# Moving the weights' low-part subtraction from VectorE to GpSimd in a streaming encoder layer

## The chip, the cores and the metric

One NeuronCore of a Trainium2 chip runs the whole program. The metric is the device time of one execution in microseconds, the median of three runs. The engines are TensorE (PE in the profile; its weight loads are PEld), VectorE (DVE), ScalarE (ACT), GpSimd (POOL) and the sync engine (SP), which here only starts DMAs. Each engine works through its own list of instructions in order and waits at semaphores that the others raise; an instruction that waits holds up all that stand behind it on its engine.

## What is computed

One layer over a prompt of 2048 frames and, with its own caches, 64 frames of a running stream, in fp32:

```python
h = rmsnorm(x, g_mix)                      # x: (T, 1024)
a, gate, q, k, v = split(h @ w_in)         # 512 | 512 | 8x64 | 8x64 | 8x64
u = a * sigmoid(gate)
c = silu(layernorm(causal_dwconv(u_ext, w_dw) + b_dw)) @ w_pw      # width 31
q, k = rmsnorm per head
beta = sigmoid(q.k / 8);  A[t,s] = beta[t,s] * prod_{s<j<t} (1 - beta[t,j])
x = x + concat(c, A @ v) @ w_out
x = x + relu(rmsnorm(x, g_ff) @ w_ff1)^2 @ w_ff2                   # 1024 -> 4096 -> 1024
```

Outputs are y, the new keys, values and conv states of both streams.

## The kernel before

**Three products for one.** Every fp32 operand of a large matmul is held as two parts in TensorE's faster fp32 format (fp32r): hi is the operand rounded to it, and lo = operand - hi. A product is the sum of hi*hi, lo*hi and hi*lo (L1941 to L1943, L2006 to L2008, L2195 to L2197, L2291 to L2293).

**Weights.** The weights are cut into 94 slabs of 128 x 1024 fp32. A ring `w_s` of 8 places in SBUF holds the slabs in the order of their use (`W`). At its first use a slab comes raw from the input into the second half of its place; then ScalarE casts it into the first half (L1187, the hi part, `hi_done`), and a subtraction in place makes the lo part in the second half (L1561, `lo_done`). SP stores the finished pair to a scratch in HBM (L722), and later uses load it from there ready made (L717). So the 94 subtractions all stand in the first third of the program.

**When a split is made.** A table `TICK` gives every step of the program a due time, and `load_tick(n)` and `split_tick(n)` the due time of slab n's load and cast. Each engine that takes part calls `splits_until(t)` at the head of its steps: it issues all splits whose tick is at most t. So the ticks fix only places in the engine's list; the time itself comes from the semaphores. ScalarE goes by `split_tick`, VectorE by `low_tick`, a tick later:

```python
def low_tick(n):
    return max(min(load_tick(n) + SPLIT_LAG + 1.0, use_of(n)[0] - 1.5), split_tick(n))
```

**Stages.** The prompt is worked off in four chunks of 512 frames. For chunk 0: `ag(0)` (conv values and gates, 8 slabs, 0 to 75 us), `kvq(0)` (keys, values, queries, 12 slabs, to 180 us), `front()` (92 slots: LayerNorm and pointwise projection of chunk 0, attention of chunk 0, and ag and kvq of chunk 1 in between, to 425 us; 2 slabs, and near its end the first 8 of the out projection), `out(0)` (the out projection, to 471 us), and `window(0)` (feed-forward of chunk 0 in 128 slots of eight groups of 16, from 471 us; 64 slabs). Into `window(0)`'s slots 39 to 115 the attention of chunk 1 is woven, about one piece a slot.

**One attention piece** (128 queries by up to 512 keys): TensorE scores (L2136), VectorE mask (L1787), ScalarE stay and beta (L1407, L1408), VectorE running product of stay (the scan, L1799), GpSimd beta times the product (L1133), and three steps later TensorE turns the result (L2144), ScalarE and VectorE split it (L1419, L1809), and TensorE multiplies it with the values.

**GpSimd's other work** before the change: the two small steps of each RMSNorm's inverse root (`norm_rstd`, L1061 and L1064), gain and inverse root of keys and queries (`kq_gain` L1081, `kq_rstd` L1091 and L1094), and one step of the LayerNorm (L1122). VectorE also does the depthwise conv, one instruction a tap (L1601), the residual additions (L1866, L1889), the norms' scaling (L1577) and all other low parts (L1586, L1662, L1667, L1871).

## Time and profile before

| | |
|---|---|
| Median of 3 runs | 2926.41 us (2919.83 to 2929.04) |
| The profiled execution | 2919.83 us, its span 2918.0 us |
| TensorE busy | 2732.9 us, 94% |
| VectorE busy | 1643.4 us, 56% |
| ScalarE busy | 1084.9 us, 37% |
| GpSimd busy | 514.0 us, 18% |
| Mean granted TensorE clock | 0.981 |

The span is the time from the first instruction to the last; the rest of the execution's time, 1.8 us, lies around it. A busy engine in this table executes an instruction or is held in one. Slices of the page (73 us each) show where the engines are full: TensorE stands at 7 to 9 tenths in the first six slices and at 9 nearly everywhere after, VectorE at 8 tenths in its second slice, GpSimd never above 3. In the rows further down, a timeline row gives start, duration, engine, source line, operation, output and inputs with their shapes, how many like instructions it merges, and in brackets the idle time before it with what ended it.

### The profile page before, as it was taken

Reading aid. Unit: us, or ns where it says so; the run is one execution under the profiler, and the core shown is the slowest. Engines: PE = TensorE matmul, PEld = TensorE weight load, DVE = VectorE, ACT = ScalarE, POOL = GpSimd, SP = SyncE. Lnnn points to the kernel's source line nnn. Section 1 sums busy time; section 2 is a strip of 40 time slices with the busy share of each in tenths; the row PEclk is TensorE's granted clock in tenths of the full one; section 3 lists DMA queues with packets and bytes.
Section 4 is the critical chain, followed back from the end, with each engine's and each line's share of the span. In section 5 each row is a group of like instructions: output and inputs, shape, how many; then the busy total and the mean of one; then the engine's idle time right before and its main releaser. Section 6 shows DMA issues by size and latency. Waiting matters only on the chain. (4 is left out here: it accounts for less than half of the span.)

```text
span 2918.0 us, 37403 instructions
## 1 busy us (share of the span) xinstructions
PE 2732.9 (94%) x13936; PEld 2274.5 (78%) x13936; DVE 1643.4 (56%) x2551; ACT 1084.9 (37%) x2177; POOL 514.0 (18%) x528
## 2 busy tenths in 40 slices
PE   7788789999999999999999998899999999999999
PEld 6666667788887777788888786677788787898887
DVE  5887776667772567366664367535777742212122
ACT  4323523456552122355552212244666631221211
POOL 1322320012220021022221022002333310000000
PEclk9999999999999999999999999999999999999999
DMA  8596597777768557565555646654355356443532
GB/s 296 214 307 221 172 340 263 276 272 265 279 231 345 210 202 264 183 223 184 176 181 205 244 146 206 216 212 161 123 185 182 134 181 247 157 186 119 199 147 91
DMA packets 262047, 616.19 MB, mean 211 GB/s; under 512 B 23217, under 2 KB 159409, under 8 KB 213741
## 3 DMA queue, kind: packets, MB, share of 16 engines
q1 hardware_dynamic: 261869, 613.80, 58.7%
q8 instruction: 114, 1.87, 0.2%
q14 instruction: 64, 0.52, 0.1%
HBM read 444.79 MB, written 168.94 MB: 210 GB/s over the span
## 5 line engine op out<-in xcount | busy, mean ns | idle before, releaser
L1941 PE MATMUL ps<-h2T_hi,w_s 128*128 128x512 f32 (+1 forms) x1280 | 465.3, 364 | 7.4 <-DMA w_s<-w_scratch 3.2
L1133 POOL TENSOR_TENSOR beta<-beta,stay 128x512 f32<-128x512 f32 (+3 forms) x328 | 311.7, 950 | 908.1 <-DVE stay L1799 907.9
L1942 PE MATMUL ps<-h2T_lo,w_s 128*128 128x512 f32 (+1 forms) x1280 | 453.9, 355 | 0.0
L1943 PE MATMUL ps<-h2T_hi,w_s 128*128 128x512 f32 (+1 forms) x1280 | 453.5, 354 | 0.0
L2195 PE MATMUL ps<-w_s,hid_hi 128*128 128x512 f32 (+1 forms) x1088 | 434.5, 399 | 7.5 <-DVE hid_lo L1871 7.5
L2196 PE MATMUL ps<-w_s,hid_lo 128*128 128x512 f32 (+1 forms) x1088 | 425.7, 391 | 0.0
L2197 PE MATMUL ps<-w_s,hid_hi 128*128 128x512 f32 (+1 forms) x1088 | 425.3, 391 | 0.0
L1871 DVE TENSOR_TENSOR hid_lo<-ps,hid_hi 128x512 fp32r<-128x512 f32 (+1 forms) x160 | 95.7, 598 | 462.9 <-ACT hid_hi L1489 462.9
L1407 ACT ACTIVATE stay<-ps 128x512 f32<-128x512 f32 (+3 forms) x328 | 173.4, 529 | 421.8 <-DVE ps L1787 221.5
L1866 DVE TENSOR_TENSOR resid<-ps,resid 128x512 f32<-128x512 f32 x256 | 174.4, 687 | 241.6 <-PE ps L2197 241.2
L1482 ACT ACTIVATE ps<-ps 128x512 f32<-128x512 f32 (+1 forms) x160 | 81.7, 511 | 531.7 <-PE ps L1943 531.4
L1941 PEld LDWEIGHTS ps<-h2T_hi,w_s 128*128 128x128 f32 x1280 | 242.6, 190 | 39.8 <-DMA w_s<-w_scratch 3.4
L1601 DVE SCALAR_TENSOR_TENSOR cacc<-uT,vecs,cacc 128x512 f32<-128x512 f32 (+1 forms) x360 | 267.3, 798 | 1.5
L1943 PEld LDWEIGHTS ps<-h2T_hi,w_s 128*128 128x128 f32 x1280 | 242.5, 189 | 32.7
L1942 PEld LDWEIGHTS ps<-h2T_lo,w_s 128*128 128x128 f32 x1280 | 243.0, 190 | 28.0 <-issue 1.0
L1799 DVE TENSOR_TENSOR_SCAN stay<-stay,stay,ones 128x512 f32<-128x512 f32 x192 | 244.6, 1274 | 0.0
L2195 PEld LDWEIGHTS ps<-w_s,hid_hi 128*128 128x128 f32 (+1 forms) x1088 | 201.7, 185 | 52.4 <-DVE hid_lo L1871 8.5
L2197 PEld LDWEIGHTS ps<-w_s,hid_hi 128*128 128x128 f32 (+1 forms) x1088 | 201.5, 185 | 48.2
L2196 PEld LDWEIGHTS ps<-w_s,hid_lo 128*128 128x128 f32 (+1 forms) x1088 | 202.0, 186 | 42.7 <-issue 0.5
L2144 PE MATMUL ps<-ident,beta 128*128 128x128 f32 (+1 forms) x1104 | 175.9, 274 | 33.7 <-DVE aT_lo L1809 32.8
L1809 DVE TENSOR_TENSOR aT_lo<-ps,aT_hi 128x512 fp32r<-128x512 f32 (+3 forms) x328 | 189.7, 579 | 13.3 <-ACT aT_hi L1419 8.2
L2144 PEld LDWEIGHTS ps<-ident,beta 128*128 128x128 f32 (+1 forms) x1104 | 131.8, 140 | 76.7 <-issue 50.6
(196 smaller groups left out, 4815.1 us busy)
## 6 DMA issues: line engine op xcount, KB each, us to landing
w_s<-w_scratch SPq DMA_DIRECT2D x282, 1024.0 KB, 7.8
w_scratch<-w_s SPq DMA_DIRECT2D x94, 1024.0 KB, 8.5
w_raw<-in_w_ff SPq DMA_DIRECT2D x64, 512.0 KB, 5.5
a_k<-k_scratch SPq DMA_DIRECT2D x80, 256.0 KB, 3.9
a_v<-v_scratch SPq DMA_DIRECT2D x80, 256.0 KB, 4.0
a_q<-q_scratch SPq DMA_DIRECT2D x64, 256.0 KB, 4.7
w_raw<-in_w_in SPq DMA_DIRECT2D x20, 512.0 KB, 7.4
mix_scratch<-ohl SPq DMA_DIRECT2D x66, 128.0 KB, 2.8
```

Source lines behind the costliest of these rows:

```text
L1133: nc.gpsimd.tensor_tensor(v[0:q.r, 0:n], v[0:q.r, 0:n], stay[q.z % 3][0:q.r, 1:n + 1], ALU.mult).then_inc(s_a, 1)
L1601: nc.vector.scalar_tensor_tensor(out=acc, in0=uT[:, k, tap:tap + wd], scalar=vecs[:, k, tap:tap + 1], in1=acc, op0=ALU.mult, op1=ALU.add). ...
L1799: nc.vector.tensor_tensor_scan(v[0:q.r, 0:q.n][:, ::-1], v[0:q.r, 0:q.n][:, ::-1], ones[0:q.r, 0:1].to_broadcast([q.r, q.n]), init, ALU.mu ...
L1809: ins = nc.vector.tensor_tensor(aT_lo[:, o, 0:full, q.t * P:q.t * P + q.r], bank[:, 0:full * q.r].rearrange("p (a b) -> p a b", a=full), a ...
L1866: nc.vector.tensor_tensor(v, ps[0:r, ff_bank(c, e, 4 * ns + ev), :], v, ALU.add).then_inc(f2_add, 1)
L1941: nc.tensor.matmul(out, w[0], x[0], start=start, stop=False)
L1942: nc.tensor.matmul(out, w[0], x[1], start=False, stop=False)
L1943: return nc.tensor.matmul(out, w[1], x[0], start=False, stop=stop)
L2144: ins = nc.tensor.transpose(ps[0:w, T_BANK + q.z % 2, b * q.r:(b + 1) * q.r], beta[q.z % 4][0:q.r, b * P:b * P + w], ident[0:q.r, 0:q.r])
L2195: nc.tensor.matmul(o, hid_hi[x][:, k, q0:q0 + r], wh[:, c0:c0 + BANK], start=k == 0, stop=False)
L2196: nc.tensor.matmul(o, hid_lo[x][:, k, q0:q0 + r], wh[:, c0:c0 + BANK], start=False, stop=False)
L2197: ins = nc.tensor.matmul(o, hid_hi[x][:, k, q0:q0 + r], wl[:, c0:c0 + BANK], start=False, stop=k == 3)
```

## The change

The subtraction that makes the low part of a slab is issued by GpSimd instead of VectorE. `splits_until` goes from VectorE's list to GpSimd's with all of its calls, at the head of the same steps; it goes by `split_tick` there, and `low_tick` is dropped. In `ag(0)` GpSimd's four `norm_rstd` now stand at the steps 4 to 7, each ahead of that step's splits; in `out` the splits stand ahead of the second-half norms.

```diff
-def low_tick(n):
-    return max(min(load_tick(n) + SPLIT_LAG + 1.0, use_of(n)[0] - 1.5), split_tick(n))
...
         @block.gpsimd
         def _(pool):
+            at = {"split": 0}
+
+            def splits_until(t):
+                while at["split"] < len(FIRST_ORDER) and split_tick(FIRST_ORDER[at["split"]]) <= t:
+                    n = FIRST_ORDER[at["split"]]
+                    pool.wait_ge(hi_done, FIRST[n] + 1)
+                    nc.gpsimd.tensor_tensor(w_s[:, n % RING, SLAB:2 * SLAB], w_raw[:, n % RING, SLAB:2 * SLAB],
+                                            w_s[:, n % RING, 0:SLAB].bitcast(F32), ALU.subtract).then_inc(lo_done, 1)
+                    at["split"] += 1
...
             def ag(c):
-                for i in range(4 if c == 0 else 0):
-                    norm_rstd(0, 1, i)
+                for a in range(8):
+                    if c == 0 and a >= 4:
+                        norm_rstd(0, 1, a - 4)
+                    splits_until(TICK["ag", c, a] + 2)
...
             def window(c):
                 for s in range(window_slots(c)):
+                    splits_until(TICK["win", c, s] + 2)
...
                 for i in range(nt):
+                    splits_until(TICK["out", c, nt + i] + 2)
                     norm_rstd(1, c, i)
...
         @block.vector
         def _(dve):
-            at = {"split": 0}
-
-            def splits_until(t):
-                while at["split"] < len(FIRST_ORDER) and low_tick(FIRST_ORDER[at["split"]]) <= t:
...
```

The calls in `kvq` and `front` move in the same way, at the head of each step. What this does to the order of the instructions, in two places:

GpSimd in `window(0)`, slot 82 (of 128), in the attention of chunk 1; `beta_136<-beta_136,stay_139` with 512 columns is the product of the piece whose rows of the trace stand at 770 us. Before:

```order
L1133 TENSOR_TENSOR beta_134<-beta_134,stay_137 128x511
L1133 TENSOR_TENSOR beta_135<-beta_135,stay_138 128x512
L1133 TENSOR_TENSOR beta_136<-beta_136,stay_139 128x512
L1133 TENSOR_TENSOR beta_133<-beta_133,stay_137 128x127
L1133 TENSOR_TENSOR beta_134<-beta_134,stay_138 128x255
```

And after the change (its line 1143 is line 1133 of before, and 1057 is the moved subtraction):

```order
L1143 TENSOR_TENSOR beta_134<-beta_134,stay_137 128x511
L1143 TENSOR_TENSOR beta_135<-beta_135,stay_138 128x512
L1057 TENSOR_TENSOR w_s<-w_raw,w_s 128x1024 x4
L1143 TENSOR_TENSOR beta_136<-beta_136,stay_139 128x512
L1143 TENSOR_TENSOR beta_133<-beta_133,stay_137 128x127
L1057 TENSOR_TENSOR w_s<-w_raw,w_s 128x1024
L1143 TENSOR_TENSOR beta_134<-beta_134,stay_138 128x255
```

Four subtractions now stand ahead of a piece's product. The four second-matrix slabs of a group have one tick, so they come as a block; the first-matrix slabs come one at a time. On VectorE the block stood behind that piece's scan (L1799), a step later.

GpSimd in `front()`, slots 68 to 72, around 390 us; `hrs` is the inverse root of the key and query norms, `raw_kq` takes the gain. Before:

```order
L1133 TENSOR_TENSOR beta_136<-beta_136,stay_138 128x511
L1081 TENSOR_TENSOR raw_kq<-raw_kq,gq 128x512
L1091 TENSOR_SCALAR hrs<-hss 128x8
L1094 TENSOR_TENSOR hrs<-hrs,neghalf 128x8
L1081 TENSOR_TENSOR raw_kq<-raw_kq,gq 128x512
```

After:

```order
L1143 TENSOR_TENSOR beta_136<-beta_136,stay_138 128x511
L1089 TENSOR_TENSOR raw_kq<-raw_kq,gq 128x512
L1057 TENSOR_TENSOR w_s<-w_raw,w_s 128x1024 x4
L1099 TENSOR_SCALAR hrs<-hss 128x8
L1102 TENSOR_TENSOR hrs<-hrs,neghalf 128x8
L1089 TENSOR_TENSOR raw_kq<-raw_kq,gq 128x512
```

Here the block of four stands between a query tile's gain and its inverse root.

## Rows read from the trace of the kernel before

**Rows 1.** Stretches by stage: stretch, length, busy us per engine, granted clock, DMA share, GB/s.
```profile
0.00:180.00 180.00, 136.57 (x610) 112.22 (x611) 136.43 (x180) 66.63 (x105) 55.57 (x50) 0.96 0.76 271
...
471.00:900.00 429.00, 423.02 (x2054) 349.64 (x2055) 294.23 (x439) 220.63 (x399) 62.48 (x68) 0.99 0.71 259
```

**Rows 2.** The moved subtraction, L1561: count, ns min/median/max; then who waited (us, times).
```profile
L1561 DVE TENSOR_TENSOR w_s<-w_raw,w_s x94: 1204/1218/1958, 26.0 to 892.7; 128x1024 fp32r<-128x1024 f32 x94
...
  PE ps L1941: 3.1, 2
...
  PE ps L2006: 2.6, 1
```

**Rows 3.** TensorE's waits, 0 to 180 us: who, for whom, us in total, times, longest.
```profile
PE ps L1961 <- DVE hT_second_lo L1586: 13.4, 3, 8.0
```

**Rows 4.** GpSimd's groups by shape: count, then busy us, mean ns of one.
```profile
L1133 POOL TENSOR_TENSOR beta<-beta,stay 128x512 f32<-128x512 f32 x192 | 210.0, 1094 | 414.2 <-DVE stay L1799 414.2
...
L1133 POOL TENSOR_TENSOR beta<-beta,stay 128x127 f32<-128x127 f32 x32 | 13.1, 410 | 214.5 <-DVE stay L1799 214.5
```

**Rows 5.** Timeline, 61 to 72 us, VectorE: start us, us, engine, line, operation.
```profile
61.36 6.05 DVE L1601 SCALAR_TENSOR_TENSOR cacc<-uT,vecs,cacc 128x512 f32<-128x512 f32 x9
67.33 3.49 DVE L1561 TENSOR_TENSOR w_s<-w_raw,w_s 128x1024 fp32r<-128x1024 f32 x3
70.73 0.69 DVE L1621 TENSOR_TENSOR uT<-ps,sgate 128x512 f32<-128x512 f32 x1
```

**Rows 6.** Timeline, 64 to 72 us, GpSimd.
```profile
64.88 6.00 POOL L1061 TENSOR_SCALAR rstd<-ssum 128x1 f32<-128x1 f32 x1 [3.39 <-ACT squares L1208]
```

**Rows 7.** Timeline, 386 to 404 us, VectorE, at the out projection's first slabs.
```profile
392.43 4.62 DVE L1561 TENSOR_TENSOR w_s<-w_raw,w_s 128x1024 fp32r<-128x1024 f32 x4
396.97 2.41 DVE L1601 SCALAR_TENSOR_TENSOR cacc_second<-uT,vecs,cacc_second 128x512 f32<-128x512 f32 x2
399.31 0.68 DVE L1685 TENSOR_TENSOR kn<-raw_kq,hrs 128x512 f32<-128x512 f32 x1
```

**Rows 8.** Timeline, the same stretch, GpSimd.
```profile
391.32 2.02 POOL L1094 TENSOR_TENSOR hrs<-hrs,neghalf 128x8 f32<-128x8 f32 x1
```

**Rows 9.** Timeline, the same stretch, TensorE; in brackets the idle time before.
```profile
403.31 1.09 PE L2018 MATMUL ps<-ident,packed 128*128 128x128 f32 x4 [13.23 <-DVE packed L1662]
```

**Rows 10.** Timeline, 452 to 470 us, VectorE, before the first feed-forward window.
```profile
453.78 4.62 DVE L1561 TENSOR_TENSOR w_s<-w_raw,w_s 128x1024 fp32r<-128x1024 f32 x4
458.32 0.68 DVE L1889 TENSOR_TENSOR resid<-ps,resid 128x512 f32<-128x512 f32 x1
...
461.90 1.28 DVE L1577 SCALAR_TENSOR_TENSOR xn<-resid,rstd,g_row 128x1024 f32<-128x1024 f32 x1
```

**Rows 11.** Timeline, 452 to 462 us, GpSimd.
```profile
460.55 0.55 POOL L1064 TENSOR_TENSOR rstd<-rstd,neghalf 128x1 f32<-128x1 f32 x1
```

**Rows 12.** Timeline, 765 to 783 us, ScalarE, in the feed-forward window.
```profile
768.47 3.90 ACT L1187 CAST w_s<-w_raw 128x1024 fp32r<-128x1024 f32 x4
```

**Rows 13.** Timeline, the same stretch, VectorE.
```profile
768.76 1.27 DVE L1799 TENSOR_TENSOR_SCAN stay<-stay,stay,ones 128x512 f32<-128x512 f32 x1
...
770.60 5.11 DVE L1561 TENSOR_TENSOR w_s<-w_raw,w_s 128x1024 fp32r<-128x1024 f32 x4
```

**Rows 14.** Timeline, the same stretch, TensorE: the transposes of that piece.
```profile
776.98 0.60 PE L2144 MATMUL ps<-ident,beta 128*128 128x128 f32 x4
```

**Rows 15.** Two like places, at 640 and 828 us: ScalarE's casts, TensorE's transposes.
```profile
642.99 3.91 ACT L1187 CAST w_s<-w_raw 128x1024 fp32r<-128x1024 f32 x4
...
651.60 0.38 PE L2144 MATMUL ps<-ident,beta 128*128 128x128 f32 x2
...
829.83 3.90 ACT L1187 CAST w_s<-w_raw 128x1024 fp32r<-128x1024 f32 x4
...
838.81 0.63 PE L2144 MATMUL ps<-ident,beta 128*128 128x128 f32 x4
```

**Rows 16.** A short stretch after one TensorE wait: busy us, granted clock.
```profile
134.90:138.30 3.40, 2.72 (x11) 2.52 (x12) 3.40 (x6) 3.40 (x6) 0.00 (x0) 0.50 0.77 224
```

More of the change, by code:

```diff
@@ L1098, in kvq @@
                 for s in range(len(kvq_events(c))):
+                    splits_until(TICK["kvq", c, s] + 2)
                     kq_gain(c, s)
@@ L1103, in front @@
                 for t in range(FRONT):
+                    splits_until(TICK["win", -1, t] + 2)
                     for n, step in ln_step(0, t):
@@ L1147, in out @@
                     norm_rstd(0, c + 1, i)
+                    splits_until(TICK["out", c, min(i, 2 * nt - 1)] + 2)
                 for i in range(nt):
+                    splits_until(TICK["out", c, nt + i] + 2)
                     norm_rstd(1, c, i)
@@ L1554, in _ @@
         def _(dve):
-            at = {"split": 0}
-            def splits_until(t):
-                while at["split"] < len(FIRST_ORDER) and low_tick(FIRST_ORDER[at["split"]]) <= t:
-                    n = FIRST_ORDER[at["split"]]
-                    dve.wait_ge(hi_done, FIRST[n] + 1)
-                    nc.vector.tensor_tensor(w_s[:, n % RING, SLAB:2 * SLAB], w_raw[:, n % RING, SLAB:2 * SLAB],
-                                            w_s[:, n % RING, 0:SLAB].bitcast(F32), ALU.subtract).then_inc(lo_done, 1)
-                    at["split"] += 1
             def norm_scale(which, c, i):
@@ L1630, in ag @@
                 for m in range(CB):
-                    splits_until(TICK["ag", c, 2 * m] + 2)
                     for s in range(ns):
                         gated(c, m, s, (2 * m * ns + s) % 4)
-                    splits_until(TICK["ag", c, 2 * m + 1] + 2)
                     if m < CB - 1:
@@ L1693, in kvq @@
                 for s in range(n + 1):
-                    splits_until(TICK["kvq", c, min(s, n - 1)] + 2)
                     if s < n:
@@ L1708, in front @@
                 for t in range(FRONT):
-                    splits_until(TICK["win", -1, t] + 2)
                     if t < ln0(0):
@@ L1841, in window @@
                 for s in range(window_slots(c)):
-                    splits_until(TICK["win", c, s] + 2)
                     e, pos = s // se, s % se
@@ L1893, in out @@
                         norm_scale(0, c + 1, i)
-                    splits_until(TICK["out", c, min(i, 2 * nt - 1)] + 2)
                     if i < nt:
@@ L1899, in out @@
                 for i in range(nt):
-                    splits_until(TICK["out", c, nt + i] + 2)
                     add(1, i)
@@ L1913, in _ @@
                 norm_lo(0, 0, i)
-            splits_until(0.0)
             dve.wait_ge(ck_hi, 1)
```

## The prediction

> **What bounds the kernel now.** I read the busy times by stage first, then who waits for the moved instruction, then the timelines of the places where TensorE stands idle near it. TensorE is the bound: in the feed-forward window of chunk 0 it is busy 423.02 of 429 us, with VectorE at 294.23 and GpSimd at 62.48 [rows 1]. There an instruction taken off VectorE gives back nearly nothing, since TensorE's idle time in that whole stretch is 6 us. Only the first 180 us are loose: TensorE 136.57 of 180, VectorE 136.43, much of it in one unbroken run [rows 1]. The 94 moved subtractions stand between 26.0 and 892.7 us; a median one takes 1.218 us, 94 x 1.218 = 114 us of VectorE's time, and TensorE waited for them directly only 3.1 + 2.6 = 5.7 us [rows 2]. So the change can win at most what hangs on VectorE's order near a TensorE gap, and can lose wherever GpSimd's list, so far light, is in time only by a few us.
>
> **The new price of one.** GpSimd does the same kind of operation, two fp32 tensors of SBUF into SBUF, on 512 columns in 1.094 us and on 127 in 0.410 [rows 4]. That is 0.684 us for 385 columns, 1.78 ns a column, so 1024 columns take 1.094 + 512 x 0.00178 = 2.0 us. The output type differs (fp32r); no row of GpSimd shows it. Bounds: no less than 1.2, VectorE's own time, and up to 2.4, were the new output type to cost as much again as a whole small instruction (0.41); I take 2.0, from the rows most like it. All 94: 188 us on GpSimd instead of 114 on VectorE.
>
> The page "GPSIMD Engine Reference" of the Trainium skill (§ Performance versus the Vector engine) gives 4497 ns for a two-input fp32 addition of 2048 columns, and calls the time-shared read port the floor. By it, estimated, 1024 columns would be 2.25 us; this trace's rows are faster than the page's figure, 1.78 ns a column against 2.2, so I stay at the rows. With 2.25 each block of four would be 1 us later and the sum some 4 us higher.
>
> **The two engines hold each other up.** At 64.88 us GpSimd starts a step on 128 x 1 values that takes 6.00 us [rows 6]. All this time VectorE runs conv taps and subtractions back to back, both with two inputs in SBUF; the step ends at 70.88, just as VectorE begins L1621, which reads PSUM [rows 5]. It also goes the other way: at 396.97 two taps take 2.41 us where nine take 6.05 elsewhere, that is 1.34 for two [rows 5, 7]; the 1.1 us more is GpSimd's gain step. So a moved subtraction is not freed time on VectorE: when VectorE wants two SBUF inputs, it waits up to 2.0 us for what it used to do in 1.2.
>
> The page "SBUF — State Buffer" of the Trainium skill (§ Who interferes with whom) says that a VectorE instruction with two SBUF inputs contends with a GpSimd one that reads SBUF, and that the first to start keeps the other out for its whole length. By that rule, the trace agrees (the 6.00 us). The page on trace analysis in the skill ("Perfetto Trace Analysis", § Optimizing Scalar/DVE Operations) warns that moving work between these two engines might not help for this reason.
>
> **Stage by stage.** Everything below is time that TensorE gains or loses.
>
> *0 to 180 us (20 subtractions).* Off VectorE come 20 x 1.2 = 24 us. What could go: the direct waits, 5.7 us, and of the 13.4 us at which TensorE waits for the turned norms of chunk 1 (longest 8.0) [rows 3], which stand in VectorE's list behind the subtractions, perhaps half; at best 12 us. Against it: GpSimd has 20 x 2.0 = 40 us more here, and gain and inverse root of the keys, for which VectorE's own norm waits, now queue behind them. VectorE's runs of taps can hold a subtraction back 6 us as in rows 6, and the last key slab already came too late by 2.6 us. At worst three such delays show halfway: 8 us. I take 0, between -12 and +8.
>
> *Around 390 us (block of 4).* VectorE's 4.62 us of subtractions stand directly in the chain to the longest TensorE wait, 13.23 us, by way of L1685 at 399.31 [rows 7, 9]. They go; but L1685 needs the inverse root, whose second step now ends at 391.32 + 2.02 = 393.3 [rows 8], and this now stands behind 4 x 2.0 = 8 us of the block. It comes then at 401 or a little later, if VectorE's taps get in between: I take +1, between -4.5 (all of the 4.62 comes back) and +4.
>
> *Before the window, 453 us (block of 4).* The 4.62 us at 453.78 hold back the residual addition at 458.32 [rows 10], from which a serial chain leads to the window's first matmul. They go, 3 us or so of the addition's delay. But the block now stands ahead of the inverse root of the third tile, which before ended at 460.55 + 0.55 = 461.1 [rows 11]: from about 453.8, when VectorE's scaling lets go, 8.0 us of block end at 461.8, and 0.8 us later the root is there, at 462.6. The scaling that waits for it began at 461.90 [rows 10]. So +0.7, rounded to +1, between -3 and +3.
>
> *In the window, attention slots.* At slot 82 ScalarE's four casts start at 768.47 and take 3.90 us, so the first is done at 769.5 [rows 12]. GpSimd's block of four runs from there to 777.5, then the piece's product, 1.09 us [rows 4], to 778.6. TensorE turned this piece at 776.98 [rows 14], so it waits 1.6 us. The two like places: 642.99 + 1.0 + 8.0 + 0.64 (255 columns, between the two rows 4) = 652.6 against 651.60, 1.0 late; 829.83 + 1.0 + 8.0 + 1.09 = 839.9 against 838.81, 1.1 late [rows 15]. That is 3.7 us. In 8 us VectorE wants about one scan, 1.27 us [rows 13], which reads two SBUF inputs, and when it gets in between, the block is 1.3 us longer: 3.7 + 3 x 1.3 = 7.6 us. Three more places of the same pattern (slots 42 and 66 and the tail) are milder: together 2 us, an estimate. So +10, between +3 (the product is late only where the sum says so, and a part of it is made up) and +18 (2.4 us each: 1.6 us more a block, and two scans). The single subtractions of the first-matrix slabs, 2 us each, are hidden: at slot 82 the scan ended at 770.03 and the product by 771.1, 5.9 us ahead of its turn [rows 4, 13, 14]. What VectorE gives back here: at most the 6 us of idle time in rows 1, I take -2.
>
> *The clock.* At 134.9 us, where TensorE waits for a short while, the granted clock stands at 0.50 for 3.4 us [rows 16]: the lower of its two levels, 1.2 GHz, at which TensorE does half the work, so 1.7 us are lost. If two of the five new waits do the same: +3, between 0 and +8.
>
> Sum: 0 + 1 + 1 + 10 - 2 + 3 = +13 us. The profiled execution took 2919.83 us, its span 2918.0; with the change 2933. It is the fastest of the three runs; on their median, 2926.41, which is what is compared, 2939 us.
>
> **Rivals.**
> *The relief cancels the delay.* VectorE is the later engine in the first 180 us, and a subtraction that no longer stands behind its taps can start right at its cast. If GpSimd wins its turns there, -8 there and -2 at 453 us stand against +10 in the window: 2926 us. For it: rows 3. Against: rows 6.
> *Faster.* One mechanism, at 390 us and in the first 180: VectorE's list is what decides, and GpSimd gets SBUF at each boundary between VectorE's instructions: -12, -4.5, -3, and in the window only the plain +3.7 with -2: -18, 2909 us. It decides if a subtraction costs under 1.6 us, so that a block ends before the product or root behind it is wanted. Against: rows 4, a straight line through shapes.
> *Starvation.* GpSimd loses every boundary while VectorE runs taps, as for 6.00 us in rows 6; slabs come late in the first two projections, TensorE waits, and the clock falls: +8, +4, +3, +15, +3: +33 us, 2959 us.
>
> **How the numbers follow.** The forecast has 0.54, with a range of its own of 2932 to 2948 us; cancelling 0.22; faster 0.09; starvation 0.15. About 0.3%, 9 us, is what a measurement of this kernel can tell from no change: below 2917.6 is faster, above 2935.2 slower. Faster takes the 0.09, less a little, 0.08. Within 0.3%: the 0.22 of the cancelling and 0.08 of the forecast's lower edge, 0.30. Slower: 0.46 + 0.15 and the remainder, 0.62. The range 2921 to 2956 leaves out most of the faster case and half of starvation.
>
> **What would show it.** Right: the subtraction on GpSimd at a median of 2.0 us or a little more, with a tail of 3 us and above in the first 160 us; in the window, TensorE waits at L2144 behind GpSimd's products at some five places, most 16 slots apart, each 1 to 3 us, each behind a block of four; VectorE's busy time down by less than 114 us, as its scans and taps lengthen; around 390 us a TensorE wait of still 12 to 15 us. Wrong: a subtraction of 1.6 us or less; no wait behind a product in the window; the 8.0 us wait near 104 us gone.

## The result and the profile after

The changed kernel takes 2975.92 us (2970.78 to 2979.04), the kernel before, in runs beside it, 2925.1 us (2919.83 to 2929.04). The ratio is 1.0175, with a 95% interval of 1.016 to 1.0191: 50.8 us slower, where the forecast was 13. The direction was right and the size was not; the time is above the range of 2921 to 2956. The profiled execution took 2970.43 us, its span 2968.6, at a mean granted clock of 0.971 (before: 0.981).

The groups of the changed kernel by shape show where VectorE's time went (count, then busy us and mean ns of one):

```profile
L1057 POOL TENSOR_TENSOR w_s<-w_raw,w_s 128x1024 fp32r<-128x1024 f32 x94 | 243.5, 2612 | 243.8 <-ACT w_s L1200 243.8
L1604 DVE SCALAR_TENSOR_TENSOR cacc<-uT,vecs,cacc 128x512 f32<-128x512 f32 x240 | 194.5, 866 | 1.1
L1604 DVE SCALAR_TENSOR_TENSOR cacc_second<-uT,vecs,cacc_second 128x512 f32<-128x512 f32 x120 | 132.8, 1147 | 0.6
```

The same two groups of conv taps in the kernel before:

```profile
L1601 DVE SCALAR_TENSOR_TENSOR cacc<-uT,vecs,cacc 128x512 f32<-128x512 f32 x240 | 170.6, 767 | 1.0
L1601 DVE SCALAR_TENSOR_TENSOR cacc_second<-uT,vecs,cacc_second 128x512 f32<-128x512 f32 x120 | 89.2, 783 | 0.6
```

A subtraction takes 2.61 us, not 2.0. VectorE lost some 115 us of subtractions and got 24 + 44 us of longer taps in exchange. The 192 longest scans (L1798) took 10.7 us more (mean 1329 ns against 1274), the shorter ones together some 11 us, and the low part of the attention output (L1820) 8 us. Its busy time fell only from 1643.4 to 1638.2 us.

TensorE's waits in the changed kernel (for whom; us in total, times, longest), with the rows that are new or longer:

```profile
PE ps L2013 <- DVE packed L1663: 22.7, 2, 16.9
PE ps L2139 <- POOL beta L1143: 17.1, 5, 4.5
PE ps L1956 <- DVE hT_second_lo L1589: 14.7, 3, 9.4
PE ps L2190 <- DVE hid_lo L1869: 12.0, 2, 6.2
PE ps L1956 <- DVE uT L1624: 6.5, 1, 6.5
PE ps L2090 <- DVE cacc_second L1604: 3.8, 4, 1.6
```

The second row is the one forecast: five waits behind a beta product. Before, L2144 had none on GpSimd. The third was 13.4 us [rows 3], the first 13.2, the fourth 7.5, the sixth 1.6, and the fifth wasn't there. Two of these rows mix new waits with old ones. Of the fourth, 6.2 us lie at 1920 us, where the kernel before has its 7.5 too; new are 5.78 us at 522 us. Of the first, 5.7 us lie at 176 us; there the kernel before had a wait of 5.75 us at a neighbouring matmul, put down to ScalarE (kqT), of which 3.5 are left.

To see where the end moved, I set the two traces' matmuls side by side by their number in TensorE's list, which is the same in both. How much later the same matmul starts, changed kernel against before: 0.9 us earlier at 33 us of the trace before and 4.1 earlier at 83, 6.6 later at 104, 13.7 at 387, 17.4 at 403, 19.3 at 468, 34.5 at 600, 54.5 at 846, and 50.6 at the end. One caution: of ten kernels of the experiments in which VectorE and GpSimd work in the front just as before, the traces are 6 to 12 us behind the one trace of before at 387 us as well, and within 0.6 us of it at 104. What adds up between the two is the scatter of single executions (the one trace of before is the fastest of its kernel's four runs), so the front as a whole is judged by medians below, and the steps behind 387 us by the alignment: +3.7 and +1.9 for the two blocks ahead of the window, +15.2 for the early window (468 to 600; all of it has come by 541), +20.0 from there to the end of attention. Behind it nothing is added.

### The profile page after: what moved, and what is told of

It reads as the page before. It is cut to its first block and busy times, and to the rows that moved or that the text cites. A ratio compares the mean times of both kernels' runs of the same rounds, so it can differ in the third digit from the quotient of the medians.

```text
span 2968.6 us, 37403 instructions
## 1 busy us (share of the span) xinstructions
PE 2754.2 (93%) x13936; PEld 2290.0 (77%) x13936; DVE 1638.2 (55%) x2457; ACT 1084.7 (37%) x2177; POOL 758.1 (26%) x622
## 5 line engine op out<-in xcount | busy, mean ns | idle before, releaser
L1143 POOL TENSOR_TENSOR beta<-beta,stay 128x512 f32<-128x512 f32 (+3 forms) x328 | 325.2, 994 | 728.4 <-DVE stay L1798 728.3
L1057 POOL TENSOR_TENSOR w_s<-w_raw,w_s 128x1024 fp32r<-128x1024 f32 x94 | 243.5, 2612 | 243.8 <-ACT w_s L1200 243.8
L1604 DVE SCALAR_TENSOR_TENSOR cacc<-uT,vecs,cacc 128x512 f32<-128x512 f32 (+1 forms) x360 | 290.0, 861 | 1.6
L1798 DVE TENSOR_TENSOR_SCAN stay<-stay,stay,ones 128x512 f32<-128x512 f32 x192 | 255.3, 1329 | 0.0
```

The costliest lines, as they stand in the source:

```text
L1057: nc.gpsimd.tensor_tensor(w_s[:, n % RING, SLAB:2 * SLAB], w_raw[:, n % RING, SLAB:2 * SLAB], w_s[:, n % RING, 0:SLAB].bitcast(F32), ALU.s ...
L1143: nc.gpsimd.tensor_tensor(v[0:q.r, 0:n], v[0:q.r, 0:n], stay[q.z % 3][0:q.r, 1:n + 1], ALU.mult).then_inc(s_a, 1)
L1604: nc.vector.scalar_tensor_tensor(out=acc, in0=uT[:, k, tap:tap + wd], scalar=vecs[:, k, tap:tap + 1], in1=acc, op0=ALU.mult, op1=ALU.add). ...
L1798: nc.vector.tensor_tensor_scan(v[0:q.r, 0:q.n][:, ::-1], v[0:q.r, 0:q.n][:, ::-1], ones[0:q.r, 0:1].to_broadcast([q.r, q.n]), init, ALU.mu ...
```

## The experiments

Two causes stand against each other. **L**, the lock: a subtraction of GpSimd keeps VectorE's operations with two SBUF inputs out for its whole length. **Q**, the queue: what stands behind the subtractions in GpSimd's own list comes late. K is a price of the fp32r output. "us on before" is the difference of the medians in runs on the same chip.

### One part of the change at a time

Three kernels give only a part of the subtractions to GpSimd, by their number in the order of first use; VectorE keeps the rest. Where the work changes hands, the next engine first waits for the other's last low part (a line not shown):

```diff
+def moved(x):
+    return x < 20             # in the others: 34 <= x < 54;  x >= 54
...
                     n = FIRST_ORDER[at["split"]]
+                    if not moved(at["split"]):          # on VectorE: if moved(...)
+                        at["split"] += 1
+                        continue
```

> GpSimd makes only the first 20 low parts (those used up to 180 us), VectorE the other 74 as before. Theory L (the two engines exclude each other at SBUF, and a VectorE instruction with two SBUF inputs waits out a whole GpSimd subtraction of 2.5 us): the loss stays in this stage and is what the changed kernel had lost by 180 us, +8 to +11 us over before, and the front's attention is as before. Rival Q (only the order of GpSimd's list costs, products and roots behind blocks): these 20 stand mostly singly, so +3 us or less. Rival K (what is lost early is only the lower granted clock after TensorE's waits and is regained): within 3 us of before.

Measured: 2936.11 us, ratio 1.0041 [1.0028, 1.0055], +12.4 us on before. The 6.5 us wait on uT is there, at the same matmul.

> GpSimd makes only the 20 low parts of slabs 34 to 53 (feed-forward window, slots 3 to 36, where VectorE still runs conv taps of chunk 1 and no attention product stands in GpSimd's list). Theory L: VectorE's taps wait for whole subtractions, the low parts of the hidden layer come late behind them: +10 to +15 us over before. Rival Q: nothing of GpSimd's list is wanted there, so 0 to +2 us. Rival R (the wait of the changed kernel near 520 us is an after-effect of its lateness in the earlier stages): 0 to +2 us as well.

Measured: 2942.18 us, 1.006 [1.0044, 1.0077], +18.4 us. In the kernel before, GpSimd does nothing at all from 471 to 540 us and only four LayerNorm steps up to 600, so no product, gain or root can come late there: this is L by itself, in a stretch to which the forecast had given nothing.

> GpSimd makes only the 40 low parts of slabs 54 to 93 (feed-forward window, attention slots). Both L and Q expect a loss here; by the alignment of the two traces +17 to +22 us over before. Of it, Q alone (products behind a block of four at 2.35 to 2.5 us each) accounts for five waits of 1 to 4.5 us, some 12 to 17 us, with the clock's share +3 to +5. Rival A (the stages' losses are not additive, since a loss early changes where blocks fall): p_first20, p_taps and p_att together miss the changed kernel's 50 us by over 12 us.

Measured: 2950.18 us, 1.0089 [1.0065, 1.0114], +26.4 us, with the same five waits, 17.1 us, as the whole change. All three came out somewhat above the range expected from L or from the alignment (by 1, 3 and 4 us), which their intervals allow.

The three add up to 57 us, against 50.8 for all 94, and the two blocks between them (3.7 and 1.9 by the alignment) aren't in the three; with them it is 63. The intervals of the three ratios reach some 4, 5 and 7 us to either side, that of the whole 5. The 12 us too many are at the edge of what this scatter allows, so that the parts just add up is neither shown nor excluded.

### The order in GpSimd's list

All 94 on GpSimd, but behind the slot's other work in the front and the window:

```diff
             def window(c):
                 for s in range(window_slots(c)):
-                    splits_until(TICK["win", c, s] + 2)
                     if c + 1 < NC:
...
                             att(c + 1, step)
+                    splits_until(TICK["win", c, s] + 2)
```

> The changed kernel, all 94 low parts on GpSimd, but in the front and in the window a slot's subtractions are issued behind that slot's attention product, gain and inverse root instead of ahead of them. Theory Q: most of the waits behind products go, -12 to -20 us against the changed kernel, about 2958 us. Theory L: the blocks hold the port as long as before, VectorE's scans and taps are as late, and the next slot's product stands behind the block: -0 to -6 us, 2970 us or more.

Measured: 2963.57 us, 1.0129 [1.0113, 1.0146], +39.8 us: 11 us of the 50.8 come back, at the lower edge of what Q expected. The waits behind a product shrink from 17.1 to 3.4 us; those on uT and hid_lo stay. By the alignment the attention slots now cost 8.2 us instead of 20.0, and TensorE reaches 468 us 23.5 us late instead of 19.3: this order helps in the attention slots and not in the front.

### The lock, in the early window

The changed kernel's VectorE and GpSimd there, in the timeline from 500 us on (start, length, engine, line; xN merges like instructions):

```profile
501.63 9.18 DVE L1604 SCALAR_TENSOR_TENSOR cacc_second<-uT,vecs,cacc_second 128x512 f32<-128x512 f32 x4
510.73 0.68 DVE L1869 TENSOR_TENSOR hid_lo<-ps,hid_hi 128x512 fp32r<-128x512 f32 x1
511.33 10.60 DVE L1604 SCALAR_TENSOR_TENSOR cacc_second<-uT,vecs,cacc_second 128x512 f32<-128x512 f32 x4
521.86 0.68 DVE L1869 TENSOR_TENSOR hid_lo<-ps,hid_hi 128x512 fp32r<-128x512 f32 x1
522.46 2.72 DVE L1604 SCALAR_TENSOR_TENSOR cacc_second<-uT,vecs,cacc_second 128x512 f32<-128x512 f32 x4
...
502.01 19.37 POOL L1057 TENSOR_TENSOR w_s<-w_raw,w_s 128x1024 fp32r<-128x1024 f32 x7 [16.80 <-ACT w_s L1200]
```

Seven subtractions run for 19.37 us, 2.77 each. Beside them four taps take 10.60 us, 2.65 each; beside none, four take 2.72. Each tap waits out one subtraction. With two SBUF inputs it can't start while GpSimd reads, and hid_lo, which reads PSUM, takes its usual 0.68 but stands in line behind the four taps. TensorE waits 5.78 us for the second hid_lo:

```profile
522.59 0.79 PE L2190 MATMUL ps<-w_s,hid_hi 128*128 128x512 f32 x1 [5.78 <-DVE hid_lo L1869]
```

Behind this wait the granted clock is 0.50 from 522 to 527 us, and by the alignment both together cost 7.7 us. Another 6.9 us come at 562 to 575 us, where TensorE takes up the last taps' results (cacc_second, four short waits, at a granted clock of 0.63 from 561 to 575), as the taps themselves end late. Of the held-up taps the Trainium skill says the same ("SBUF — State Buffer", § Who interferes with whom): an exclusion for the length of an instruction, and none against a GpSimd instruction that only writes. The first half agrees with these rows, the second is what the next three kernels try.

The first gives the same 20 to GpSimd in four pieces; the others leave all subtractions to VectorE and put something else in their 20 places:

```diff
+                    for q in range(0, SLAB, SLAB // 4):   # 4 x 256 columns
+                        e = nc.gpsimd.tensor_tensor(... SLAB + q:SLAB + q + SLAB // 4 ...)
+                    e.then_inc(lo_done, 1)
...
+                        pool.wait_ge(hi_done, FIRST[n] + 1)
+                        for _ in range(8):                # fills only; with reads: 4 x
+                            nc.gpsimd.memset(spare[:], 1.0)   # tensor_tensor(spare, spare, spare, mult)
```

> The same 20 slabs of the early window as in the kernel that moves only these (2942.18 us, +18.4 on the kernel before), but each subtraction is four GpSimd instructions of 256 columns instead of one of 1024. Theory L (a GpSimd instruction that reads SBUF keeps VectorE's fp32 taps out until it ends, so a tap waits out a whole 2.5 us instruction): a tap now waits for at most a quarter, some 0.65 us, so the taps' excess and with it the loss shrink to a third or less, and the gain on the kernel that moves these in one piece is 8 to 14 us; the price is that each subtraction takes longer on the clock (over 3 us from first piece to last), since taps get in between pieces. Theory Q (what the loss comes from is the place of the subtraction in GpSimd's list and its late result): the same work in the same place, four instruction starts more, so +18 to +22 on the kernel before. A third reading, that both engines only share the port in time and the sum of the work is what counts, gives the same as before, +18, whatever the pieces.

Measured: 2927.88 us, 1.0006 [0.9996, 1.0017], +1.8 us.

> VectorE keeps all 94 subtractions, as in the kernel before. At the 20 places of the early window GpSimd instead fills a spare 256-column tile eight times (writes only, about 2.4 us a place by the 0.2 us of a 128-column fill), whose content nobody uses. Theory L, where it is reading that keeps VectorE out: no change, 0 to +3 us on the kernel before, and taps of the usual 0.77 us. Theory Q: GpSimd's list is as late as in the kernel that moves the 20 subtractions, and what hangs on its convolution products and rms roots is as late, +10 to +18.

Measured: 2926.71 us, 0.9993 [0.998, 1.0006], +0.7 us.

> VectorE keeps all 94 subtractions. At the 20 places of the early window GpSimd instead multiplies the spare 256-column tile by itself four times (two SBUF reads and one write, about 2.5 us a place), whose content nobody uses. Theory L: the taps wait for pieces of 0.6 us and VectorE carries the subtractions besides, +5 to +14 us on the kernel before, and always more than with the fills, in which GpSimd is as long busy. Theory Q: the same as with the fills, within 3 us.

Measured: 2937.23 us, 1.0037 [1.0023, 1.0052], +11.2 us. The deciding rows, the second group of taps and GpSimd's own, for the pieces:

```profile
L1071 POOL TENSOR_TENSOR w_s<-w_raw,w_s 128x256 fp32r<-128x256 f32 x80 | 69.4, 904 | 53.5 <-ACT w_s L1216 53.5
L1635 DVE SCALAR_TENSOR_TENSOR cacc_second<-uT,vecs,cacc_second 128x512 f32<-128x512 f32 x120 | 102.5, 893 | 0.6
```

for the fills:

```profile
L1071 POOL MEMSET spare<- 128x256 f32 x160 | 49.9, 312 | 75.5 <-ACT w_s L1222 65.9
L1641 DVE SCALAR_TENSOR_TENSOR cacc_second<-uT,vecs,cacc_second 128x512 f32<-128x512 f32 x120 | 89.3, 784 | 0.6
```

and for the reads:

```profile
L1071 POOL TENSOR_TENSOR spare<-spare 128x256 f32<-128x256 f32 x79 | 73.2, 926 | 46.7 <-ACT w_s L1224 40.0
L1643 DVE SCALAR_TENSOR_TENSOR cacc_second<-uT,vecs,cacc_second 128x512 f32<-128x512 f32 x120 | 97.8, 854 | 0.6
```

GpSimd busy without reading costs nothing: a tap takes 784 ns as before (783). Reading costs. With pieces the port changes hands after 0.9 us instead of 2.7, hid_lo is no longer late, and nearly all of the 18.4 us is gone though the 120 taps still take 13 us more than before. The length of one read is not all that counts: the reads on the spare tile are as short as the pieces (0.93 us) and cost 11.2 us, but there VectorE has its own 20 subtractions to do as well. That VectorE's slack hides the longer taps in the one kernel and not in the other is argued from this and wasn't tried by itself. L holds here.

### The instruction's price

Behind the end of the last convolution work, on spare tiles:

```diff
+            for x in range(12):
+                nc.gpsimd.tensor_tensor(probe[...], probe[...], probe[...], ALU.subtract)   # fp32 out
+                nc.gpsimd.tensor_tensor(probe_r[:], probe[...], probe[...], ALU.subtract)   # fp32r out
```

> The kernel before, and behind its last convolution product, where VectorE has no taps left, GpSimd does 12 pairs of 128x1024 subtractions on spare tiles, one with an fp32 output and one with an fp32r output, and 6 fills of 128x1024. It tells how much of the 2.53 us that a subtraction takes in the changed kernel is the instruction and how much is waiting for VectorE. If the forecast's 2.0 us was right for a free port and the rest is contention (rival R): 1.8 to 2.1 us for both. If the rounding of the output to fp32r costs time (theory K): 1.8 to 2.0 us for fp32 and 2.3 to 2.4 us, the shortest in the changed kernel, for fp32r. The fills: about 1.1 to 1.6 us.

Measured, in one profiled execution:

```profile
L1185 POOL TENSOR_TENSOR probe_r<-probe 128x1024 fp32r<-128x1024 f32 x12 | 28.8, 2397 | 0.9
L1182 POOL TENSOR_TENSOR probe<-probe 128x1024 f32<-128x1024 f32 x12 | 28.8, 2397 | 0.9
L1189 POOL MEMSET probe<- 128x1024 f32 x6 | 5.7, 955 | 0.3
```

2.40 us for either output. K falls, and so does the 2.0 of the forecast: of the mean 2.61 us in the changed kernel 2.40 is the instruction, and the other 0.21 is put down to waiting for VectorE, which was not measured by itself. The fills, at 0.96 us, are shorter than expected.

### Both cures on all 94, and a small mix

Pieces everywhere, then pieces and the behind order together, then a kernel in which GpSimd takes only numbers 0, 1, 11 and 30 to 33 in one piece. They are built from the edits above; the last one also places two of numbers 30 to 33 ahead of the third root of `out(0)` and two behind its last scaling.

> The changed kernel, all 94 subtractions on GpSimd in the same places of its list, but each as four instructions of 256 columns. Theory L (most of the +50 us is VectorE kept out for the length of a whole 1024-column instruction): at the 20 slabs of the early window this took +18.4 down to +2, so if the hold sets the loss everywhere, +5 to +18 us on the kernel before; the taps' excess is then some 45 us instead of 80. Theory Q (in the attention slots the loss is GpSimd's own time ahead of the beta products, which pieces don't shorten, and rather lengthen, as a quarter takes 0.74 us by itself, 3.0 us for four): that part of the loss stays, five waits of some 3.4 us behind a product and what follows them, so +22 to +35 us. The sum of both as read from the kernels that moved one part each: the attention slots' 26 stay, the other parts shrink to some 5, +30.

Measured: 2979.5 us, 1.0183 [1.0165, 1.02], +52.0 us. The sum expected was +30; it missed by 22 us. Pieces gave 16.6 us on the early window's 20 and nothing on all.

> All 94 subtractions on GpSimd in four pieces each, and issued behind the slot's product, gain and root in the front and the window instead of ahead of them, so both causes are taken away at once. In one piece this order gave +39.8 us on the kernel before. If theories L and Q together are the whole of the loss: -4 to +6 us on the kernel before, and no wait on a beta product and none over 3 us on uT or hid_lo. If something else weighs (the clock that falls after each wait, weights that come late for a matmul, contention that pieces don't cure): +10 or more.

Measured: 2959.93 us, 1.0116 [1.0098, 1.0134], +32.4 us: the expectation missed by 26 us. The alignment shows where: 25.5 us later at 460, 27.3 at 600, 46.7 at 846. The early window is cured, the front and the attention slots aren't. Its waits name what is left:

```profile
PE ps L2142 <- POOL beta L1146: 13.6, 5, 3.9
PE ps L2004 <- POOL w_s L1058: 7.7, 4, 4.2
PE ps L1959 <- DVE hT_second_lo L1592: 17.8, 3, 12.5
```

A subtraction in pieces keeps GpSimd longer (4 x 0.91 = 3.6 us on average), so that a block behind one slot's product is still running when the next slot's product is due, and in the first 180 us the low part itself comes late for its matmul (second row), which it doesn't when all 94 are in one piece.

> The kernel before, in which GpSimd takes 7 of the 94 subtractions, in one piece: numbers 0, 1 and 11 of the order of first use, which stand where VectorE delays the first matmuls, and 30 to 33, which in the kernel before stand between VectorE's last additions of the first chunk's output; GpSimd does two of these ahead of its third rms root there and two behind its last. Theory: where VectorE is the engine that TensorE waits for and runs no taps, GpSimd's subtraction is free. The changed kernel was 4.1 us ahead of the kernel before at 82 us for this reason. Expected -3 to -7 us. If GpSimd's reads hold up VectorE's other SBUF operations there (norm scaling) as they do the taps: 0 to +4.

Measured: 2924.9 us, 0.9995 [0.9981, 1.0009], 2.6 us faster by the medians, which can't be told from none, and a little less than expected. TensorE's wait at the slab due at 82 us, number 11, didn't shrink either: 4.4 us in its trace, now for GpSimd, against 2.6.

### The attention slots

That pieces gave nothing on all 94 was the reason for three more kernels, all with the 40 of the attention slots alone: fills in GpSimd's 40 places, while VectorE keeps all subtractions; the subtractions in pieces; the subtractions in one piece behind the product.

> VectorE keeps all 94 subtractions. In the attention slots, at the 40 places where the changed kernel has GpSimd subtract, GpSimd waits for the same rounded half and then fills the spare 256-column tile eight times (2.5 us a place by the 0.312 us of a fill in the early-window kernel, which cost nothing there). Nobody uses the content, and fills don't keep VectorE waiting, so only GpSimd's own lateness is left. Theory Q (in the attention slots the loss is that lateness, a beta product behind two subtractions): most of the +26.4 of the kernel that moves these 40, +15 to +26. Theory L (taps and scans held up, as in the early window): 0 to +4.

Measured: 2956.34 us, 1.0092 [1.0075, 1.0109], +24.8 us. The timeline of GpSimd, and of TensorE at the piece for which slot 82 was worked out:

```profile
797.07 11.95 POOL L1071 MEMSET spare<- 128x256 f32 x32 [4.19 <-ACT w_s L1222]
808.98 1.46 POOL L1165 TENSOR_TENSOR beta<-beta,stay 128x512 f32<-128x512 f32 x2
...
810.12 1.11 PE L2184 MATMUL ps<-ident,beta 128*128 128x128 f32 x4 [5.50 <-POOL beta L1165]
```

> GpSimd takes only the 40 subtractions of the attention slots, as in the kernel with +26.4 us, but each in four pieces. Theory Q: a subtraction in pieces takes longer (3.4 us against 2.5 in the kernel with all 94 in pieces), so the products are later still: +32 to +42. Theory L: pieces let the taps and scans in, +8 to +20.

Measured: 2964.06 us, 1.0114 [1.0093, 1.0135], +32.6 us.

> GpSimd takes only the 40 subtractions of the attention slots, in one piece each, but behind the slot's product instead of ahead of it. Theory Q: the five waits on a beta product are gone, and with them two thirds or more of the +26.4: +5 to +11. Theory L: the same hold-ups in another order, +20 to +28.

Measured: 2934.27 us, 1.0013 [1.0001, 1.0025], +2.8 us. The wait rows of the three, in the order fills, pieces, behind; one fence each:

```profile
PE ps L2184 <- POOL beta L1165: 23.5, 5, 5.5
```

```profile
PE ps L2178 <- POOL beta L1159: 26.0, 5, 6.1
```

```profile
PE ps L2175 <- POOL beta L1156: 3.4, 3, 1.3
```

The block of four in pieces, for the same slot as the fills above:

```profile
792.91 12.03 POOL L1071 TENSOR_TENSOR w_s<-w_raw,w_s 128x256 fp32r<-128x256 f32 x16 [4.21 <-ACT w_s L1216]
```

Here Q holds. GpSimd busy with fills, which lock nobody out, costs as much as the subtractions do. The alignment, into which the scatter of the other stages doesn't enter, shows that the length of the block sets the price. From 600 to 846 us TensorE falls back by 23.4 us with whole subtractions (9.78 us a block of four in the changed kernel, row below), by 31.3 us with fills (11.95) and by 31.7 us with pieces (12.03): two blocks of one length, one reading and one not, cost the same (one execution each). The same subtractions behind the product cost 8.1 us by the alignment and 2.8 by the medians (interval 0.3 to 7.3). By the medians alone, the fills (24.8) and the pieces (32.6) lie 8 us apart, at the edge of their intervals (5 and 6 us to either side), so a small share of the lock isn't excluded. What the pieces win from the lock in the early window they lose in GpSimd's own time: here, and by the alignment in the front too, where the kernel with all 94 in pieces is 28.8 us late at 468 against 19.3 in one piece. So on all 94 it came out even.

### The front, and the two cures each in its place

Fills in the places of the first 20; and 60 subtractions on GpSimd, the early window's in pieces, the attention slots' whole and behind the product.

> VectorE keeps all 94 subtractions. At the places of the first 20 in GpSimd's list, GpSimd waits for the rounded half and fills the spare 256-column tile eight times (2.5 us), whose content nobody uses. The first 20 on GpSimd gave +12.4 us. If that is GpSimd's own lateness (gain products and roots behind subtractions; theory Q): +8 to +16. If it is taps and the other SBUF operations of VectorE held up, so that uT comes late at 89 us (theory L): 0 to +3, and no wait on uT.

Measured: 2924.35 us, 1.0005 [0.9993, 1.0016], -0.5 us, and no wait on uT. So the 12.4 us of the first 20 need GpSimd's reads: L. (Fills also leave out that a low part made by GpSimd could itself come late; in the kernel that moves the first 20 no TensorE wait is put down to one.) The changed kernel's rows there, VectorE and GpSimd:

```profile
79.08 10.64 DVE L1604 SCALAR_TENSOR_TENSOR cacc<-uT,vecs,cacc 128x512 f32<-128x512 f32 x8
89.64 1.27 DVE L1580 SCALAR_TENSOR_TENSOR xsecond<-xsecond,rstd,g_row 128x1024 f32<-128x1024 f32 x1
90.83 0.68 DVE L1624 TENSOR_TENSOR uT<-ps,sgate 128x512 f32<-128x512 f32 x1
...
81.53 5.30 POOL L1057 TENSOR_TENSOR w_s<-w_raw,w_s 128x1024 fp32r<-128x1024 f32 x2
```

and the same eight taps before:

```profile
74.25 5.39 DVE L1601 SCALAR_TENSOR_TENSOR cacc<-uT,vecs,cacc 128x512 f32<-128x512 f32 x8
```

The taps take 5.3 us more beside the subtractions; uT stands behind them, and TensorE waits 6.52 us for it.

> GpSimd takes the 60 subtractions of the window: the 20 of the early window in four pieces each, the 40 of the attention slots in one piece behind the slot's product; VectorE keeps the first 34. If the two mechanisms (taps held up in the early window; products late in the attention slots) are separate and are all of that part of the loss, the rests add up: +2 and +2.8, so +2 to +8 us on the kernel before, where the same 60 in the changed kernel's form cost +18 and +26. If they aren't separate, or the cure of one feeds the other: +12 or more.

Measured: 2933.5 us, 1.003 [1.0019, 1.0042], +8.7 us. The same 60 in the changed kernel's form cost 18.4 + 26.4 = 44.8 us. Four fifths of that are cured by the two measures, each in the place of its cause. The rest is 4 us more than the two rests added (1.8 + 2.8), by the median just outside what was expected; the intervals (5.6 to 12.3 for this kernel, 3 to 4 us to either side for each of the two rests) don't tell it from scatter. No version found beats the kernel before by more than can be measured.

## Why the forecast was right in sign and wrong in size

The step that failed first is one in two places: what a subtraction on GpSimd takes from VectorE's taps, and so from what stands behind them, stood at 0 in the sum. By the medians of the kernels that move one part each it is 12.4 + 18.4 = 30.8 us. The next is the length of a block of four, 8.0 us in the sum and 9.8 to 11.1 measured.

- **Price of one, 2.0 us: wrong.** 2.40 idle, 2.61 in place. The line through two small shapes [rows 4] was carried on to twice the length of the longer, and came out 0.4 us short. The upper bound, 2.4, holds the idle price, but not for the reason given: the output type costs nothing. The estimate from the Trainium skill's "GPSIMD Engine Reference" (§ Performance versus the Vector engine) was 2.25 us; the measured 2.40 is above that as well.
- **0 to 180 us, taken as 0: wrong.** The first 20 alone cost 12.4 us (interval 8 to 16), above the bound of 8. The relief came: at 83 us of the trace before TensorE was 4.1 us ahead of it (the kernels with an unchanged front 0.3 behind to 0.8 ahead). At the next matmul that needs uT it was gone, and 2.6 us more; behind that wait the granted clock is 0.50 from 91 to 96 us, and TensorE is 4.9 us late. The forecast had the evidence for the lock [rows 5 to 7] but counted it against GpSimd, which may be held up for 6 us. In words it had the other side too (VectorE "waits up to 2.0 us" for its turn), but no term of this stage or the next counts it against VectorE, whose in-order list carries uT and the turned norms.
- **The early window, no term at all: the largest omission,** 18.4 us by the medians (interval 13 to 23), 15.2 us by the alignment. [Rows 1] give GpSimd 62.48 of 429 us there, and for the first 69 of those a view of the stretch shows nothing at all:

```profile
471.00:540.00 69.00, 67.03 (x275) 53.05 (x276) 53.24 (x73) 25.43 (x35) 0.00 (x0) 0.96 0.61 221
```

  The last busy time is GpSimd's, 0.00, and the one in the middle VectorE's, 53.24 of 69 us, mostly taps, with the hid_lo that TensorE needs behind them. I asked only what waits for GpSimd, found nothing, and wrote nothing. The question was what VectorE does while GpSimd reads. The "starvation" rival had the two engines the wrong way round: GpSimd did not starve, the taps did.
- **Around 390 us, +1: the mechanism right, the size +3.7.** The chain is the one of the forecast, root to L1686 to TensorE; its rows:

```profile
412.99 0.52 POOL L1099 TENSOR_SCALAR hrs<-hss 128x8 f32<-128x8 f32 x1
413.60 2.02 POOL L1102 TENSOR_TENSOR hrs<-hrs,neghalf 128x8 f32<-128x8 f32 x1
...
415.65 1.74 DVE L1686 TENSOR_TENSOR kn<-raw_kq,hrs 128x512 f32<-128x512 f32 x1 [0.20 <-POOL hrs L1102]
```

  On the old time scale (13.7 us less) the root ends at 401.9, forecast 401 or a little later, and L1686 starts at 402.0 instead of 399.31 [rows 7], 2.6 late. It then takes 1.74 us instead of 0.68, as GpSimd's next gain step (L1089) runs beside it: 1.1 more, in sum 3.7. TensorE's wait grew from 13.23 [rows 9] to 16.94 us. The block itself ran 11.08 us, not 8.0. The 4.62 us taken off VectorE went into the taps: four of them take 7.99 us at 400 us and five 6.96 at 408, where nine take 6.05 elsewhere [rows 5].
- **453 us, +1: the mechanism right, the size +1.9.** The chain is again the one of the forecast, block to root to scaling:

```profile
470.00 10.30 POOL L1057 TENSOR_TENSOR w_s<-w_raw,w_s 128x1024 fp32r<-128x1024 f32 x4 [1.07 <-ACT w_s L1200]
...
481.24 1.28 DVE L1580 SCALAR_TENSOR_TENSOR xn<-resid,rstd,g_row 128x1024 f32<-128x1024 f32 x1 [5.10 <-POOL rstd L1070]
```

  On the old time scale (17.4 us less) the block starts at 452.6, forecast 453.8, but runs 10.30 us, not 8.0, and the scaling starts at 463.8 instead of 461.90 [rows 10].
- **Attention slots, +10 with -2 given back and +3 for the clock: right in kind and place, less than half in size,** 11 against 26.4 us by the medians. The five waits are there, 2.3, 4.5, 2.6, 3.7 and 3.9 us. Slot 82 was put at 1.6 and measured 3.73. The rows of the changed kernel there:

```profile
813.30 9.78 POOL L1057 TENSOR_TENSOR w_s<-w_raw,w_s 128x1024 fp32r<-128x1024 f32 x4 [4.21 <-ACT w_s L1200]
823.04 2.02 POOL L1143 TENSOR_TENSOR beta<-beta,stay 128x512 f32<-128x512 f32 x2
...
824.57 1.12 PE L2139 MATMUL ps<-ident,beta 128*128 128x128 f32 x4 [3.73 <-POOL beta L1143]
```

  The block is 1.8 us longer than the 8.0 of the sum; 1.6 + 1.8 = 3.4 of the 3.73 are then explained. The waits sum to 17.1, against 7.6 + 2 forecast. Behind them the granted clock fell. The stretch from 621 to 846 us had 1.00 before, the changed kernel's 660 to 910 has 0.97:

```profile
660.00:910.00 250.00, 235.24 (x1211) 198.93 (x1210) 165.29 (x244) 139.87 (x278) 141.18 (x88) 0.97 0.70 250
```

  3% of 250 us is at most 7.5 us lost to it, the upper end of the forecast's 0 to 8. The -2 given back isn't to be seen.

In sum, from the parts: 12.4 + 18.4 + 26.4 and some 6 for the two blocks are 63 us where the whole is 50.8. How much of the 12 is scatter of the medians and how much a delay that a later wait swallows stays open. Numbers 20 to 33, with the two blocks among them, weren't run alone.

## What to carry to other kernels

Before an instruction with SBUF inputs goes from VectorE to GpSimd, read both lists: what stands behind it on GpSimd and when that is wanted, and what VectorE does with two SBUF inputs in the same time and what stands behind that. The two need opposite cures, short pieces for the second and a later place for the first, and short pieces make the first worse. An idle GpSimd in a stretch says nothing about the price; VectorE's mix of operations there does.

## What the hardware showed that was not expected

- When both engines want SBUF all the time, they alternate instruction by instruction: four taps in 10.60 us beside seven subtractions in 19.37. Neither starves, and VectorE, whose instruction is the short one (0.68 us), loses most. The 6.00 us for which a small GpSimd step was held up [rows 6] led me to expect VectorE to win; why that one step got no turn isn't shown.
- A fill of 128 x 256 by GpSimd takes 312 ns beside VectorE's taps; a multiplication of that tile by itself takes 0.61 us at its shortest and 0.93 on average beside them.
- The fp32r output costs GpSimd nothing: 2397 ns either way.
- The shortest piece of 256 columns takes 0.72 us, so a subtraction in pieces is 2.9 us at best, against 2.40 whole.
